# Four quarters in the product that updates the transposed inverse, and a split subtraction

## The edit

In the product PxT, output of head 1 goes to the other half of the partitions, so that rows and columns of the array differ for it. VectorE's update of TT then reads head 1's halves across: one operation over both heads becomes three in levels 1 to 4. In level 5 there are two before and after, and the second reads across.

```diff
                     for m, x, a, half, swapped in quadrants:
                         if l < LEVELS - 1 or a == 1:
-                            ins = pe.matmul(of(wide[x], 1)[swapped, m, :], prod[swapped, x, m, :], TT[swapped, x, m, :],
+                            ins = pe.matmul(of(wide[x], 1)[half, m, :], prod[swapped, x, m, :], TT[swapped, x, m, :],
                                             start=True, stop=True)
...
                     pe(f"PxT{l}")
-                    if l < LEVELS - 1:
-                        ins = dve.tensor_tensor(TT[:], TT[:], of_both(wide, 1), ALU.subtract)
-                    else:
-                        for x in X:
-                            half = lower_of[x]
-                            ins = dve.tensor_tensor(TT[half, x], TT[half, x], of(wide[x], 1)[half], ALU.subtract)
+                    places = [(0, slice(0, P), slice(0, P)), (1, FIRST, SECOND), (1, SECOND, FIRST)] if l < LEVELS - 1 else \
+                        [(0, SECOND, SECOND), (1, FIRST, SECOND)]
+                    for x, kept, came_out in places:
+                        ins = dve.tensor_tensor(TT[kept, x], TT[kept, x], of(wide[x], 1)[came_out], ALU.subtract)
                     ins.then_inc(done, 1)
```

## What the kernel has to compute

```python
a_mat = jnp.where(tri_strict, jnp.einsum('bhnid,bhnjd->bhnij', k_beta, k) * decay, 0.0)
t_mat = lax.linalg.triangular_solve(eye + a_mat, jnp.broadcast_to(eye, a_mat.shape),
                                    left_side=True, lower=True)
u = jnp.einsum('bhnij,bhnje->bhnie', t_mat, v_beta)
w = jnp.einsum('bhnij,bhnjd->bhnid', t_mat, k_beta * jnp.exp(g_cum)[..., None])
```

## Where the time went without the edit

| | |
|---|---|
| time, median of 3 runs | 625.96 us (623.67 to 626.1) |
| the profiled execution: time | 624.09 us |
| its span, slowest core (core 4) | 622.2 us |
| spans of the eight cores | 614.4 to 622.2 us |
| TensorE (PE) busy | 476.0 us, 76% of the span |
| VectorE (DVE) busy | 337.9 us, 54% |
| ScalarE (ACT) busy | 166.5 us, 27% |
| GpSimd (POOL) busy | 240.1 us, 39% |

### One profiled run, no edit

How to read it: one execution, slowest core, us unless ns; L and a number is a source line. 1 busy time by engine, 2 the same in 40 slices (tenths; PEclk the granted TensorE clock), 3 DMA queues, 4 the chain that set the end, 5 groups by cost and what they waited for, 6 DMA issues and landing times. The chain is left out here.

```text
span 622.2 us, 10465 instructions; the slowest of 8 cores (614.4 to 622.2 us)
## 1 busy us (share of the span) xinstructions
PE 476.0 (76%) x4252; PEld 294.9 (47%) x4252; DVE 337.9 (54%) x734; ACT 166.5 (27%) x294; POOL 240.1 (39%) x206
## 2 busy tenths in 40 slices
PE   3596899999999799999999997843535616566555
PEld 1364587787778687877778645521101001000001
DVE  3784866667666657383331121387567475434442
ACT  2438611553165304652332321211001010000000
POOL 0440943032203130144331110077877777778300
PEclk9798999999999989999999998885856557555658
DMA  8721970357025700689030399599999999999993
GB/s 220 258 71 62 279 244 29 68 196 247 3 66 197 247 3 19 187 261 332 37 135 1 99 321 301 205 285 316 335 324 321 338 322 315 332 319 319 332 343 136
DMA packets 31727, 131.03 MB, mean 211 GB/s; under 512 B 4512, under 2 KB 5152, under 8 KB 27968
## 3 DMA queue, kind: packets, MB, share of 16 engines
q0 software_dynamic: 18432, 67.12, 33.0%
q1 hardware_dynamic: 13248, 63.25, 32.2%
HBM read 130.04 MB, written 0.31 MB: 210 GB/s over the span
## 5 line engine op out<-in xcount | busy, mean ns | idle before, releaser
L53 PE MATMUL ps<-h_lo,w_hi 128*128 128x512 f32 x192 | 89.6, 466 | 12.1 <-issue 5.5
L1617 PE MATMUL ps<-out_w,pf_spread 128*64 128x512 f32 x128 | 54.6, 970 | 45.4 <-DVE pf_spread L1804 23.4
L55 PE MATMUL ps<-h_hi,w_hi 128*128 128x512 f32 x192 | 76.7, 399 | 0.0
L54 PE MATMUL ps<-h_hi,w_lo 128*128 128x512 f32 x192 | 76.4, 398 | 0.0
L1793 DVE SCALAR_TENSOR_TENSOR pf_product<-late,pf_h_rows 128x1024 f32<-128x1024 f32 x32 | 39.0, 1224 | 47.9 <-DMA late<-in_down,pf_index 47.8
L1793 DVE SCALAR_TENSOR_TENSOR pf_product<-query_w,pf_h_rows 128x1024 f32<-128x1024 f32 x32 | 38.4, 1222 | 28.0 <-DMA query_w<-in_down,pf_index 28.0
L1534 POOL DMA_INDIRECT query_w<-in_down,pf_index x32 | 34.5, 1079 | 47.5 <-DVE pf_rest L1761 38.1
L1617 PEld LDWEIGHTS ps<-out_w,pf_spread 128*64 128x64 f32 x128 | 10.0, 196 | 89.6 <-DMA out_w<-in_up,pf_index 46.3
L1617 PE MATMUL ps<-pf_up_rest,pf_spread 128*64 128x512 f32 x72 | 30.1, 951 | 28.5 <-DVE pf_spread L1804 15.9
L53 PEld LDWEIGHTS ps<-h_lo,w_hi 128*128 128x128 f32 x192 | 36.8, 192 | 28.5 <-issue 14.5
L97 POOL TENSOR_TENSOR w_lo<-late,w_hi 128x1024 fp32r<-128x1024 f32 x12 | 29.3, 2450 | 35.2 <-ACT w_hi L91 31.7
(11 more groups left out here) (282 smaller groups left out, 933.8 us busy)
## 6 DMA issues: line engine op xcount, KB each, us to landing
late<-in_w_small SPq DMA_DIRECT2D x18, 1024.0 KB, 11.1
late<-in_w_kv SPq DMA_DIRECT2D x24, 512.0 KB, 10.2
late<-in_w_proj SPq DMA_DIRECT2D x3, 2048.0 KB, 10.0
mb_squares<-rows_dram SPq DMA_DIRECT2D x8, 512.0 KB, 7.6
out_w<-in_w_out SPq DMA_DIRECT2D x2, 2048.0 KB, 12.9
query_w<-in_w_query SPq DMA_DIRECT2D x2, 2048.0 KB, 25.5
late<-in_w_query SPq DMA_DIRECT2D x2, 2048.0 KB, 19.7
mb_x<-in_xT SPq DMA_DIRECT2D x4, 512.0 KB, 8.4
```

The source lines that it names most:

```text
L53: pe.matmul(out, w_hi, x_lo, start=first, stop=False)
L54: pe.matmul(out, w_lo, x_hi, start=False, stop=False)
L55: return pe.matmul(out, w_hi, x_hi, start=False, stop=last)
L1617: ins = pe.matmul(ps[halves[half], bank, part], x, weights[:, columns[half]][:, part], start=first, stop=last)
```

## A guess before measuring

TensorE was taken to bound the kernel where the change acts. A gain of 6.7 us less 0.6 and 1.6 us gave net 4.5 us, so 621.5 us was predicted, range 618.0 to 625.5 us.

## Measured

| | before | after |
|---|---|---|
| time, median | 625.69 us (623.41 to 626.12, 8 runs) | 620.45 us (615.51 to 630.16, 8 runs) |
| the profiled execution: span, slowest core | 622.2 us (core 4) | 618.7 us (core 2) |
| spans of the eight cores | 614.4 to 622.2 us | 605.5 to 618.7 us |
| TensorE busy | 476.0 us | 471.9 us |
| VectorE busy | 337.9 us | 347.1 us |

The ratio, here and in the experiments, leaves out executions in which the cores of one die ran at a lower clock, here two, among them the one of 630.16 us. It makes 0.0104 x 625.69 = 6.5 us; the plain medians differ by 5.2 us, and the slowest cores of the two profiled executions by 3.5 us.

A forecast was written before the change was run, and what follows sets the result against it.

The forecast's parts named there:

- The gain on TensorE: Product updating the transposed inverse: 0.69 us instead of 1.10 to 1.13, 0.42 us less, 16 x 0.42 = 6.7 us.
- TensorE bounds this stretch: From 285 to 320 us TensorE is busy 35.00 of 35 us; time taken from it should come off the end.
- The charge of 0.6 us: Fifth level, two row quarters into one column quarter: 0.15 us more each, 0.6 us in all.
- VectorE's 0.57 us a level: VectorE's subtraction of 0.69 us becomes three operations, 1.26 us: 0.57 us more, 9.1 us in all.
- The give-back: Before the masked product, one level in four gives back about 0.4 us, 1.6 us in all.
- The slow tap: A VectorE tap of 1.58 us before the masked product, where VectorE idled only 0.19 us.
- the net of 4.5 us: Whole kernel: 6.7 us gained, less 0.6 for the fifth level and 1.6 given back.
- the two charges: Subtracted from the gain: 0.6 us for the fifth level and 1.6 us given back before masked products.
- The strongest way to the other side: Masked products and taps late at every level: 9.1 us lands against 6.7 gained, 1.2 for level five; about 629.6 us.

## Afterwards

### Why the prediction was right, and where its terms were off

The main cause: the product that updates the transposed inverse takes 0.65 to 0.68 us of TensorE for its 32 matmuls where it took 1.10 to 1.13, because it now keeps four 64x64 quarters of the array at work and not two (a quarter is one half of the rows with one half of the columns). This alone, with VectorE's one subtraction left as it was (which makes the second head's transposed inverse of the wrong halves, with work of the same size), brought the kernel to 0.9902 of the time before (0.9868 to 0.9936), where the full change has 0.9896 (0.9867 to 0.9926). With the same four quarters sorted, so that eight matmuls in a row name one quarter, the product took 1.49 us and the kernel was slower than before, ratio 1.0135 (1.0071 to 1.0198). With the two old quarters strictly in turn it took 1.13 us, with no gain (ratio 0.9989, 0.9969 to 1.001). The Trainium skill, "TensorEngine Tiling (Array Packing)", section "Tiling Modes", says that tiles work independently and that different ones can load weights and multiply in parallel. The traces agree: the starts of the product's matmuls lie 15 ns apart on average over four quarters in turn, 29 ns over two, and 58 ns where neighbours name the same quarter (with the four sorted), so that the rate goes with the number of quarters at work.

- The gain on TensorE was put at 0.42 us a level by the neighbouring product, 6.7 us in all. It measured 0.45 us, 16 x 0.45 = 7.2 us. The step held.
- That TensorE bounds this stretch, and that the time comes off the end, held. The stretch of the levels went from 224.9 to 218.35 us (medians of the cores), or from 224.75 to 217.8 us on the cores that kept the full clock, and the part behind the mixers stayed (246.5 and 247.05 us). The ratio makes 6.5 us.
- The fifth level was charged 0.15 us a pair, as its 16 matmuls now come from two row halves into one column half. They took 0.66 us before and 0.64 us after. The charge of 0.6 us was wrong: two quarters in one column half cost the same as two on the diagonal. It was half of the way to a product of 0.96 us that was read as 16 matmuls in one quarter. By the program that product takes two row halves into one column half, as the new level 5 does, only in two groups of eight. What makes it slow is the grouping: with level 5 grouped in the same way it took 0.91 us.
- VectorE's 0.57 us a level, 9.1 us in all, measured 0.59 us and 9.2 us (337.9 to 347.1 us busy). That its idle time takes nearly all of it held. But the subtraction was to start 0.42 us earlier and end 0.15 us later. It starts only 0.29 us earlier, as it stands behind another subtraction, and what follows it starts 0.42 us later. So the idle time before the masked product fell by 0.82 us, from 1.13 and 1.22 us to 0.31 and 0.39, and not by 0.57. This did no harm where over 1 us of idle time was left to take.
- The give-back, the time that TensorE waits for the masked product, was charged with 0.4 us at one level of every pair, 1.6 us. TensorE waits so for only 0.3 to 0.8 us in all, on six of eight cores, and the split subtraction alone lengthened the stretch by 0.6 us. This is the term that was most over-sized. The slow tap was read in pair 1 and counted for all four. At the same level before, core 4 had 0.19 us of idle time in pair 1, but 1.03, 2.18 and 2.85 us in pairs 0, 2 and 3.
- So the net of 4.5 us was low by the two charges: 7.2 - 0 - 0.6 = 6.6 us is what the parts measured, and 6.55 us what the stretch shows (6.95 us on the cores that kept the full clock). That the forecast of 621.5 us lies so near to the median of 620.45 us is in part luck: the net of 6.5 us that the ratio makes would have said 619.5 us, and the plain medians are only 5.2 us apart.
- The strongest way to the other side, all of VectorE's 9 us on the path, did not come: with the split alone the ratio was 1.0012 (0.9988 to 1.0035).

### What to carry to other kernels

With matmuls of 64x64, count the different quarters that neighbours in the queue name, and not the matmuls alone. Four in turn are worth 0.45 us of 1.1 for every 32, and sorting them throws away more than that. Pay for it on an engine that has idle time at that place, and look for the shortest such gap: it alone gives something back. To know what a rearranged product will cost, look for another one in the same kernel with the same shapes and the wanted pattern, and read in the program which quarters its matmuls name, and in which order: the profile's line doesn't show it.

### What the runs showed of the hardware

In all six kernels, on 46 of the 48 cores, TensorE stops inside the changed product, in level 1 of pair 2, after 8 of its 32 matmuls. It waits for nothing that the profile shows. The stop differs from core to core: 0.4 to 2.1 us after the change, 0.6 to 2.2 us before. Core 0 after, and then core 1, TensorE's timeline:

```profile
211.25 0.30 PE L1002 MATMUL ps<-mb_TT,mb_prod 64*64 64x64 f32 x8
213.32 0.58 PE L1002 MATMUL ps<-mb_TT,mb_prod 64*64 64x64 f32 x24 [1.77 <-issue]
```

```profile
213.31 0.30 PE L1002 MATMUL ps<-mb_TT,mb_prod 64*64 64x64 f32 x8
215.12 0.58 PE L1002 MATMUL ps<-mb_TT,mb_prod 64*64 64x64 f32 x24 [1.52 <-issue]
```

And the busy time of those stretches on core 0; the granted clock is the third number from the end.

```profile
209.00:213.00 4.00, 2.55 (x81) 2.24 (x81) 1.53 (x4) 2.24 (x3) 0.61 (x1) 1.00 0.41 101
213.00:217.00 4.00, 3.68 (x59) 3.35 (x62) 2.21 (x4) 0.53 (x2) 4.00 (x4) 0.71 0.02 4
217.00:221.00 4.00, 4.00 (x88) 3.02 (x80) 1.38 (x2) 0.03 (x1) 0.35 (x1) 0.50 0.00 0
221.00:225.00 4.00, 4.00 (x49) 3.24 (x49) 3.22 (x8) 0.00 (x0) 0.00 (x0) 0.94 0.01 4
```

After the stop of 1.77 us the granted clock of core 0 fell to 0.50, which is 1.2 of 2.4 GHz, and came back some 8 us later; core 1, with 1.52 us, kept 1.00. After the change the three cores with stops of 1.8 to 2.1 us had it, and their stretch of the levels is 221.2 to 221.7 us; the other five have 217.4 to 218.8 us. So a stop that is at most 1.7 us longer goes with a stretch that is about 3.5 us longer. Before the change two cores had it. The length of the stop doesn't decide it alone: with the four quarters and VectorE's one old subtraction, two cores stopped for 1.52 us, and the clock fell on one of them and not on the other. What makes TensorE stop there was not tried. Cores with and without the lowered clock should not be compared with each other: 3.5 us is half of the effect of the change.
